# Expert weights of a mixture-of-experts block loaded from two DMA queues instead of one

## The chip, the cores and the metric

The kernel runs on one core of one Trainium2 chip. The metric is the device time of one execution in microseconds (us). Before the change it is 2190.94 us, the median of three runs (2189.0 to 2193.97 us).

## The reference, cut to what matters

The model is a two-layer hybrid transformer on 256 latent tokens and 256 context tokens of width 1024. The part that matters here is the mixture-of-experts block at the end of the second layer: eight experts, each with a gate, an up and a down matrix of float32, and each token goes to its two best experts.

```
logits = (t @ w_router)                      # t: 256 tokens x 1024
top_v, top_i = lax.top_k(logits, 2)
gates = softmax(top_v)
for e in range(8):
    w_e = sum(where(top_i == e, gates, 0))
    out = out + w_e[:, None] * ((silu(t @ wg[e]) * (t @ wu[e])) @ wd[e])   # wg, wu: 1024 x 3584; wd: 3584 x 1024
```

The three matrices of an expert hold 3 x 1024 x 3584 x 4 bytes, 44 MB; all eight experts hold 352 MB, and every expert's weights are loaded once in each execution.

## The kernel before, in words

The expert block is the last stage. It runs in waves, one wave per expert (eight here; a loop behind them handles further waves for an expert with more than 128 tokens, and it does not run with these inputs). A wave gathers up to 128 tokens of its expert by a matmul with a selection matrix (`gather`, L2373), computes gate and up (`gate_up`, matmuls at L2412), multiplies them on ScalarE and VectorE, turns the hidden rows into columns (`columns`, L2403), multiplies with the down matrix (`down`, L2462), and adds the result back to the tokens in the next wave (`scatter`, L2386). A register, `more`, says whether a wave has more than 64 tokens. If it has, TensorE runs the gate, up and down matmuls twice (two groups of 64 rows); such a wave is called double here, the others single.

Weights come in 24 chunks a wave, each 128 partitions of 3584 floats (1792 KB). Chunks 0 to 15 are gate (even) and up (odd) in turn: a pair of one gate and one up chunk covers half of the 1024 input rows ("part" 0 or 1) for 896 of the 3584 hidden columns (`p`, 0 to 3). In memory a gate or up chunk is 4 rows of 3584 bytes for each partition, 512 pieces in all. Chunks 16 to 23 are down chunks, in pairs of first and second halves, each 14336 bytes in one piece for each partition, 128 pieces in all.

The chunks go through a ring of eight slots (`expert_slot`, L411: chunk i lies in slot (i+3) mod 8), so four pairs are resident or under way. A chunk may be issued when the pair four places earlier has been multiplied: this is told by the semaphores `gu_mm` (part 0 of a `p` done), `e_grp` (part 1 done) and `dn_mm` (a down pair done). Both chunks of a pair wait for the same value. TensorE waits for both chunks of a pair before its first matmul with it (`arrive`, L2367, called for both in L2421 and L2454); each slot has its own arrival semaphore.

Before the change all chunks are issued by the sync engine (SP), in the order in which TensorE uses them, from `wave_loads` (L559 to L579; the gate and up issues are L575, the down issues L579). SP does nothing else in this stage but store the output at the end (L594). The program of GpSimd (POOL) ends with the neighbourhood attention (L722 to L730) before the expert block begins, and the program has no DMA issued by GpSimd.

Of the kernel before, what the change touches and what calls it, by code (L numbers as in the profile page):

```python
# [8 lines left out]
P = 128  # L9
# [16 lines left out]
E, FFE = 8, 3584  # L26
# [7 lines left out]
RING, REGIONS = 3, 7  # L34
GROUP = 448
RING_E, SLOT_E = 8, 8 * GROUP
# [49 lines left out]
def build(nc, A, out):  # L86
# [4 lines left out]
    with ctx:  # L91
# [9 lines left out]
        def sem(name):  # L101
            return ctx.enter_context(nc.semaphore(name))
# [157 lines left out]
        def begin(eng, me, stage):  # L260

            for e in WORKS:
                n = sum(s in WORKS[e] for s in STAGES[:STAGES.index(stage)])
                if e != me and n:
                    eng.wait_ge(done[e], n)
# [3 lines left out]
        arrived_e = [sem(f"expert_weights_arrived{i}") for i in range(RING_E)]  # L269
# [7 lines left out]
        first = {}  # L277
# [60 lines left out]
        def slot(i, shape):  # L338
            v = BIG[:, slot_of[i] * SLOT:slot_of[i] * SLOT + shape[0] * shape[1]]
            return v.rearrange("p (k n) -> p k n", k=shape[0])  # L340

        loads_before = [0] * RING
        counts, freed_by, last_in = [], [], [None] * RING
# [53 lines left out]
        def unit_parts(eng, key):  # L397

            u = unit_of[key]
            eng.wait_ge(split_l, u + 1)  # L400
            _, w, high, _, _ = units[u]
            return r12(high), r12(w)


        NGR, NPAIR = FFE // GROUP, FFE // (2 * GROUP)
        NUP, NDN = 2 * NPAIR, 2 * NPAIR
        NEC = 2 * NUP + NDN
# [3 lines left out]
        def expert_slot(i):  # L411

            at = (i + RING) % RING_E
            return at, BIG[:, at * SLOT_E:at * SLOT_E + SLOT_E]

        gu_mm, dn_mm = sem("gate_up_mm"), sem("expert_down_mm")
# [24 lines left out]
        def both(d, n):  # L441

            return 2 * (n - 1) + d + 1
# [14 lines left out]
        def pair(i, d, s):  # L458
# [16 lines left out]
        e_grp, e_silu, e_h, e_htr, e_htev, e_y, e_sc, e_add, e_zero = (sem(n) for n in (  # L475
            "group_mm", "expert_silu", "expert_h", "h_transposed", "h_columns", "y_ready", "scatter_mm", "scatter_added", "hidden_cleared"))
# [6 lines left out]

        block = ctx.enter_context(nc.Block())

        @block.sync
        def _(sp):

            def everywhere(ap, n):
                return bass.AP(tensor=ap.tensor, offset=0, ap=[[0, P], [1, n]])  # L490

            def load_ada_b(l):

                rows = A["ada_b"][l:l + 1, :].rearrange("o (g c n) -> (o c) g n", g=3, c=4)
                for r in range(2):
                    sp.dma_start(BADD[r:r + 97:32, :, :], rows).then_inc(s_bias, 16)

            def load_constants():

                sp.dma_start(CM[:, 1:, :].rearrange("p a b -> p (a b)"), A["masks"][:, P:]).then_inc(s_const, 16)  # L500
                sp.dma_start(CS[NOPE:NOPE + ROPE, :, :], A["rope"]).then_inc(s_misc, 16)
                sp.dma_start(WM[:, :], A["window"]).then_inc(s_misc, 16)
                sp.dma_start(DTB[:, 0, :], everywhere(A["ev_dt_bias"], 8)).then_inc(s_misc, 16)
                sp.dma_start(DTB[:, 1, :], everywhere(A["ev_a_log"], 8)).then_inc(s_misc, 16)
                sp.dma_start(GG[:, :], everywhere(A["ev_gdn_norm_g"], P)).then_inc(s_misc, 16)
                sp.dma_start(RW[:, :, :], A["od_router"][0].rearrange("(k p) n -> p k n", p=P)).then_inc(s_misc, 16)

            rpb = A["od_rpb"]

            def load_bias(i):  # L510

                hp, qt = N_PAIRS[i]
                if i >= NBIAS:
                    sp.wait_ge(att_max, len(M_ITEMS) + i - NBIAS + 1)
                if i >= 4:
                    sp.wait_ge(bias_in[i % 4], 64 * (i // 4))
                for a in range(2):
                    for r in range(2):
                        at = (2 * hp + a) * RPB_R * RPB_C + (WIN_R - 1 - (2 * qt + r)) * RPB_C + WIN_C - GRID_W
                        src = bass.AP(tensor=rpb.tensor, offset=at, ap=[[1, GRID_W], [RPB_C, ROWS], [1, GRID_W]])  # L520
                        sp.dma_start(BM[64 * r:64 * r + 64, i % NBIAS, a, :].rearrange("p (r k) -> p r k", r=ROWS),
                                     src).then_inc(bias_in[i % 4], 16)

            for i, (shape, source, _) in enumerate(stream):
                if first["qkv"] + 3 <= i < first["qkv"] + 6:
                    if i == first["qkv"] + 3:
                        begin(sp, None, "qkv")
                    for k in range(4):
                        load_bias(4 * (i - first["qkv"] - 3) + k)
                if i == first["up2"]:  # L530
                    sp.wait_ge(bias_zero, 2)
                    load_ada_b(1)
                if freed_by[i]:
                    sp.wait_ge(*freed_by[i])
                if i == first["out0"]:
                    sp.wait_ge(g_o, both(1, 2))
                if i == first["out0"] + 1:
                    sp.wait_ge(g_o, both(1, NT))
                if shape:
                    sp.dma_start(slot(i, shape), source).then_inc(arrived[slot_of[i]], 16)  # L540
                else:
                    for half in range(2):
                        sp.dma_start(slot(i, (KB, 512))[:, :, 256 * half:256 * half + 256],
                                     source[half]).then_inc(arrived[slot_of[i]], 16)
                if i == first["ada0_2"]:
                    sp.wait_ge(bias_zero, 1)
                    load_ada_b(0)
                if i == first["win1"]:
                    load_constants()

            for i in range(NBIAS, NP):
                load_bias(i)

            wg, wu = (A[n].rearrange("o e (b k p) n -> (o e) b p k n", b=2, p=P) for n in ("od_exp_wg", "od_exp_wu"))
            wd = A["od_exp_wd"].rearrange("o e (j p k) n -> (o e) j p (k n)", p=P, k=7)

            def wave_loads(w, e, first):  # L559

                for i in range(NEC):
                    if i >= RING_E:
                        p, part = (i - RING_E) // 4, (i - RING_E) // 2 % 2
                        sp.wait_ge(*((e_grp, NGR * w + 2 * p + 2) if part else (gu_mm, NPAIR * w + p + 1)))
                    elif not first:
                        sp.wait_ge(dn_mm, NPAIR * (w - 1) + i // 2 + 1)
                    elif i == 0:
                        begin(sp, None, "out1")
                    elif i >= RING_E - RING:
                        sp.wait_ge(*last_in[min(i - RING_E + RING, 1)])  # L570
                    at, dst = expert_slot(i)
                    if i < 2 * NUP:
                        cols = slice(2 * GROUP * (i // 4), 2 * GROUP * (i // 4) + 2 * GROUP)
                        src = (wg, wu)[i % 2][e, i // 2 % 2, :, :, cols]
                        sp.dma_start(dst.rearrange("p (k n) -> p k n", k=4), src).then_inc(arrived_e[at], 16)  # L575
                    else:
                        j = i - 2 * NUP
                        src = wd[e, j // 2, :, SLOT_E * (j % 2):SLOT_E * (j % 2) + SLOT_E]
                        sp.dma_start(dst, src).then_inc(arrived_e[at], 16)  # L579

            wave_loads(0, 0, True)
            for w in range(1, E):
                wave_loads(w, w, False)

            sp.wait_ge(rt_tab, 2)
            waves = sp.value_load(RI[0:1, 0:1], min_val=E, max_val=WAVES)
            with sp.If(waves > E):
                with sp.Fori(E, waves) as w:
                    e = sp.value_load(RI[0:1, bass.ds(w - E + 1, 1)], min_val=0, max_val=E - 1)
                    wave_loads(w, e, False)  # L590

            for t in range(2):
                sp.wait_ge(fin_ok, t + 1)
                sp.dma_start(out[0, t * P:t * P + P, :], X[:, t, :]).then_inc(s_out, 16)  # L594
            sp.wait_ge(s_out, 32)

        @block.gpsimd
        def _(pool):
# [129 lines left out]
            pool.wait_ge(bias_ok, NP)  # L728
            pool.wait_ge(att_pb, NP)
            pool.nop().then_inc(done["pool"], 1)  # L730

        @block.scalar
        def _(act):
# [1767 lines left out]
```

## Time and profile before

| | |
|---|---|
| Median of three runs | 2190.94 us |
| The profiled execution's own time | 2190.52 us |
| Its span, first to last instruction | 2188.7 us |
| Mean granted TensorE clock | 0.945 |
| PE busy | 1931.0 us (88%) |
| POOL busy | 423.1 us (19%) |
| Bytes moved by DMA | 482.30 MB, mean 220 GB/s |

PE is the matmul side of TensorE; SPq is the DMA queue of the sync engine. The page of the profile gives the busy time of each engine in 40 equal slices of the span, 54.7 us each, and below them the busy share of the 16 DMA engines and what they moved. A digit is a share in tenths, 9 is 90% or more. In the chain of waits each piece is what the last instruction was, at that time, waiting for: a piece of an engine, or a DMA from its issue to its landing. The expert block runs from about 1245 us to the end.

### The profile page before, as it was taken

The numbers are of one execution on the slowest core, as the hardware profiler recorded it, in microseconds if no ns is written. First come the engines' busy times: TensorE is split into PE (matmuls) and PEld (weight loads), VectorE is DVE, ScalarE is ACT, GpSimd is POOL, SyncE is SP. The second block draws the span as 40 slices with busy tenths as digits, with TensorE's granted clock in tenths as the row PEclk, the third lists the DMA queues.
The fourth block names the chain that finished last, engine by engine and source line by source line (L and its number), as shares of the span: only waits on it lengthen the run. The fifth ranks groups of instructions, "written<-read, shape, count | busy, mean of one in ns | idle before, by whom it ended". The sixth has DMA issues, their size and how long they took to land.

```text
span 2188.7 us, 23532 instructions
## 1 busy us (share of the span) xinstructions
PE 1931.0 (88%) x9741; PEld 1153.6 (53%) x9742; DVE 616.3 (28%) x1220; ACT 526.7 (24%) x859; POOL 423.1 (19%) x241
## 2 busy tenths in 40 slices
PE   4999679878699997996988888999988999998887
PEld 2787336776477775886865533343433333333332
DVE  3942547553300002443026321111111100211113
ACT  3322225442421211225226121111111110202021
POOL 0431450423234342434453000000000000000000
PEclk8998879998899998997999999999999999999999
DMA  8334000031245543224520689968999976999995
GB/s 325 136 147 157 1 0 1 1 116 39 77 157 202 181 154 154 77 96 108 143 68 30 244 349 413 359 256 339 419 405 419 398 305 266 385 416 408 416 409 240
DMA packets 147114, 482.30 MB, mean 220 GB/s; under 512 B 23284, under 2 KB 48229, under 8 KB 132661
## 3 DMA queue, kind: packets, MB, share of 16 engines
q1 hardware_dynamic: 146000, 477.82, 57.4%
q10 hardware_dynamic: 997, 2.75, 0.3%
q8 instruction: 95, 1.56, 0.3%
q14 instruction: 22, 0.18, 0.0%
HBM read 479.49 MB, written 1.05 MB: 220 GB/s over the span
## 4 chain that ended last, share of the span: by engine, by line
PE 55%; DMA 10%; DVE 5%; SPq 3%; ACT 2%; issue 1%; POOL 1%; DVEq 0%; ACTq 0%
PE PS L2412 18%; DMA BIG<-in_od_exp_wu 8%; PE PS L1891 8%; PE PS L1892 8%; PE PS L1893 8%; PE PS L2462 6%; SPq L575 3%; PE PS L2331 1%; DMA BIG<-in_od_exp_wd 1%; PE PS L2386 1%; PE PS L2403 1%; DVE HB L1267 1%; PE PS L1870 1%; PE PS L2377 1%; PE PS L2212 1%
## 5 line engine op out<-in xcount | busy, mean ns | idle before, releaser
L2412 PE MATMUL PS<-BIG,QB 128*64 128x448 f32 x2560 | 503.3, 551 | 40.2 <-DMA BIG<-in_od_exp_wu 22.4
L2412 PEld LDWEIGHTS PS<-BIG,QB 128*64 128x64 f32 x2560 | 186.3, 139 | 337.3 <-issue 328.1
L2462 PE MATMUL PS<-BIG,QB 128*64 128x512 f32 x1120 | 251.3, 607 | 19.9 <-issue 17.6
L616 POOL TENSOR_TENSOR BIG_parts<-BIG,QB_parts 128x2048 fp32r<-128x2048 f32 x33 | 152.6, 4627 | 281.1 <-ACT QB_parts L786 281.1
L2462 PEld LDWEIGHTS PS<-BIG,QB 128*64 128x64 f32 x1120 | 80.3, 140 | 184.9 <-issue 183.9
L616 POOL TENSOR_TENSOR BIG_parts<-BIG,BIG_parts 128x2048 fp32r<-128x2048 f32 (+1 forms) x28 | 126.0, 4500 | 247.2 <-ACT BIG_parts L786 247.2
L1892 PE MATMUL PS<-HB_parts,QB_parts 128*128 128x512 f32 x352 | 137.3, 390 | 0.0
L1892 PE MATMUL PS<-BIG_parts,BIG_parts 128*128 128x512 f32 (+1 forms) x336 | 127.4, 379 | 0.0
L1808 DVE TENSOR_TENSOR HB<-HB,PS 128x512 f32<-128x512 f32 x32 | 21.7, 687 | 311.5 <-PE PS L2386 310.4
L1891 PE MATMUL PS<-ZS_parts,BIG_parts 128*128 128x512 f32 (+1 forms) x240 | 92.5, 386 | 10.0 <-DVEq L1277 8.1
L1893 PE MATMUL PS<-BIG_parts 128*128 128x512 f32 (+1 forms) x256 | 96.1, 376 | 0.0
L1891 PE MATMUL PS<-YB_parts,BIG_parts 128*128 128x512 f32 (+1 forms) x240 | 90.5, 377 | 0.0
L1575 DVE TENSOR_TENSOR BIG<-BIG,PS 128x512 f32<-128x512 f32 x22 | 15.1, 687 | 255.1 <-ACT BIG L1055 255.1
L786 ACT ACTIVATE QB_parts<-BIG 128x2048 fp32r<-128x2048 f32 x33 | 63.1, 1911 | 94.3 <-PE PS L1893 90.3
L1817 DVE TENSOR_TENSOR MOD<-HB,PS 64x448 f32<-64x448 f32 x32 | 19.7, 614 | 232.0 <-ACT HB L1165 232.0
L1169 ACT ACTIVATE QB<-PS 128x896 f32<-128x896 f32 x32 | 29.4, 918 | 225.5 <-PE PS L2403 225.5
L1892 PE MATMUL PS<-HB_parts,BIG_parts 128*128 128x512 f32 (+1 forms) x224 | 82.7, 369 | 0.0
L1164 ACT ACTIVATE HB<-PS 64x448 f32<-64x448 f32 x64 | 34.6, 540 | 189.2 <-PE PS L2412 189.2
L1188 ACT ACTIVATE HB<-PS 64x512 f32<-64x512 f32 x20 | 11.8, 591 | 279.5 <-PE PS L2462 279.4
L1817 DVE TENSOR_TENSOR QB<-HB,PS 64x448 f32<-64x448 f32 x32 | 19.7, 614 | 195.2 <-ACT HB L1165 195.2
L1892 PEld LDWEIGHTS PS<-HB_parts,QB_parts 128*128 128x128 f32 x352 | 66.1, 188 | 13.3
L1581 DVE TENSOR_TENSOR BIG_parts<-BIG,BIG_parts 128x1024 fp32r<-128x1024 f32 x11 | 53.1, 4832 | 67.5 <-ACT BIG_parts L1063 67.5
(365 smaller groups left out, 2961.7 us busy)
## 6 DMA issues: line engine op xcount, KB each, us to landing
BIG<-in_od_exp_wg SPq DMA_DIRECT2D x64, 1792.0 KB, 19.1
BIG<-in_od_exp_wu SPq DMA_DIRECT2D x64, 1792.0 KB, 21.1
BIG<-in_od_exp_wd SPq DMA_DIRECT2D x64, 1792.0 KB, 21.7
BIG<-in_ada_w SPq DMA_DIRECT2D x24, 2048.0 KB, 8.0
BIG<-in_od_w_qkv SPq DMA_DIRECT2D x6, 2048.0 KB, 8.1
BIG<-in_ev_ffn_wg SPq DMA_DIRECT2D x11, 1024.0 KB, 8.7
BIG<-in_ev_ffn_wu SPq DMA_DIRECT2D x11, 1024.0 KB, 11.2
BIG<-in_ev_ffn_wd SPq DMA_DIRECT2D x5, 2048.0 KB, 8.8
```

What stands on the lines that cost most here:

```text
L575: sp.dma_start(dst.rearrange("p (k n) -> p k n", k=4), src).then_inc(arrived_e[at], 16)
L616: pool.tensor_tensor(r12(w), w, r12(high), ALU.subtract).then_inc(split_l, 1)
L786: act.activation(r12(high), w, ACT.Copy).then_inc(split_h, 1)
L1164: act.activation(SE[0:64, s % 2, :], PS[64:P, 2 + s % 2, 0:GROUP], ACT.Silu)
L1169: act.activation(HET[:, 7 * p:7 * p + 7, :].rearrange("p a b -> p (a b)"), PS[:, 4:6, :].rearrange("p a b -> p (a b)")[:, 0:7 * P], ACT.Co ...
L1581: dve.tensor_tensor(r12(v), v, r12(HHIGH[:, j % 2]), ALU.subtract).then_inc(h2_low, 1)
L1817: dve.tensor_tensor(to[64:P, :], SE[0:64, s % 2, :], PS[0:64, 2 + s % 2, 0:GROUP], ALU.mult)
L1891: mm(to, wl, mh, start=(k == 0), stop=False)
L1892: mm(to, wh, ml, start=False, stop=False)
L1893: last = mm(to, wh, mh, start=False, stop=(k == n_k - 1))
L2412: last = mm(PS[at:at + 64, bank, 0:GROUP], XG[:, 4 * part + k, r0:r0 + 64], wgu[u][:, k, GROUP * c:GROUP * c + GROUP], start=(part + k == ...
L2462: last = mm(PS[64 * n:64 * n + 64, bank, :], HET[:, 7 * q + k, r0:r0 + 64], halves_of[i][:, a, :], start=(q + k == 0), stop=(q == NPAIR - ...
```

## The change

The issuing function takes the engine that issues and the list of chunks that it issues. The sync engine issues the even chunks of each wave (gate chunks and first down halves), GpSimd, behind all its other work, the odd ones (up chunks and second down halves). The waits of each chunk, the slots, the order within each engine's own chunks and all of TensorE's waits are the same. The loop for further waves keeps both kinds on the sync engine.

```diff
+        def wave_loads(q, w, e, first, mine):
+            for i in mine:
...
+                    q.wait_ge(*((e_grp, NGR * w + 2 * p + 2) if part else (gu_mm, NPAIR * w + p + 1)))
+                elif not first:
+                    q.wait_ge(dn_mm, NPAIR * (w - 1) + i // 2 + 1)
+                elif i == mine[0]:
+                    begin(q, None, "out1")
+                elif i >= RING_E - RING:
+                    q.wait_ge(*last_in[min(i - RING_E + RING, 1)])
...
+                    q.dma_start(dst.rearrange("p (k n) -> p k n", k=4), src).then_inc(arrived_e[at], 16)
...
+                    q.dma_start(dst, src).then_inc(arrived_e[at], 16)
...
         @block.sync
...
-            wave_loads(0, 0, True)
-            for w in range(1, E):
-                wave_loads(w, w, False)
+            for w in range(E):
+                wave_loads(sp, w, w, w == 0, range(0, NEC, 2))
...
-                    wave_loads(w, e, False)
+                    wave_loads(sp, w, e, False, range(NEC))
...
         @block.gpsimd
...
             pool.nop().then_inc(done["pool"], 1)
+            for w in range(E):
+                wave_loads(pool, w, w, w == 0, range(1, NEC, 2))
```

## Rows read from the trace of the kernel before

**Rows 1.** The page, 40 slices: DMA engines' busy share and GB/s.

```profile
DMA  8334000031245543224520689968999976999995
GB/s 325 136 147 157 1 0 1 1 116 39 77 157 202 181 154 154 77 96 108 143 68 30 244 349 413 359 256 339 419 405 419 398 305 266 385 416 408 416 409 240
```

**Rows 2.** The chain of waits: start us, length us, what, through the expert block.

```profile
1325.49 22.49 DMA BIG<-in_od_exp_wu
1348.24 12.25 PE PS L2412 x64
...
1458.70 48.22 PE PS L2462 x224
1506.92 6.01 PE PS L2412 x32
...
1682.69 24.84 DMA BIG<-in_od_exp_wu
1707.79 12.25 PE PS L2412 x64
...
1818.26 48.22 PE PS L2462 x224
1866.47 6.01 PE PS L2412 x32
...
2138.87 27.23 DMA BIG<-in_od_exp_wd
2166.61 7.95 PE PS L2462 x28
```

**Rows 3.** Stretches: busy us by engine, PEclk, DMA share, GB/s.

```profile
core 0: us, PE busy (x) PEld busy (x) DVE busy (x) ACT busy (x) POOL busy (x), PEclk, DMA share, GB/s
10.00:15.00 5.00, 2.69 (x13) 0.78 (x17) 0.29 (x1) 1.50 (x2) 0.00 (x0) 1.00 1.01 422
1300.00:1310.00 10.00, 10.00 (x57) 4.27 (x57) 1.24 (x2) 2.00 (x3) 0.00 (x0) 1.00 1.04 431
1460.00:1470.00 10.00, 10.00 (x50) 3.42 (x48) 0.11 (x1) 0.00 (x0) 0.00 (x0) 1.00 0.35 149
1591.00:1646.00 55.00, 45.15 (x212) 18.71 (x210) 8.69 (x16) 10.27 (x15) 0.00 (x0) 0.97 1.03 405
1820.00:1830.00 10.00, 10.00 (x50) 3.40 (x48) 0.00 (x0) 0.00 (x0) 0.00 (x0) 1.00 0.31 129
1510.00:1707.00 197.00, 174.20 (x860) 72.75 (x856) 32.75 (x64) 31.63 (x48) 0.00 (x0) 0.97 1.02 413
1872.00:2166.00 294.00, 256.62 (x1258) 101.89 (x1254) 53.83 (x100) 48.05 (x73) 0.00 (x0) 0.97 1.01 408
```

**Rows 4.** The page, DMA issues: count, KB each, median us to landing.

```profile
BIG<-in_od_exp_wg SPq DMA_DIRECT2D x64, 1792.0 KB, 19.1
BIG<-in_od_exp_wu SPq DMA_DIRECT2D x64, 1792.0 KB, 21.1
BIG<-in_od_exp_wd SPq DMA_DIRECT2D x64, 1792.0 KB, 21.7
```

**Rows 5.** Timeline of SP's issues: start us, us, engine, line, operation.

```profile
1470.91 0.38 SPq L575 DMA_DIRECT2D BIG<-in_od_exp_wg  x1
1471.34 0.78 SPq L575 DMA_DIRECT2D BIG<-in_od_exp_wu  x1
...
1600.37 4.33 SPq L575 DMA_DIRECT2D BIG<-in_od_exp_wg  x1
```

**Rows 6.** The page, DMA queues: packets, MB, share of 16 engines.

```profile
q1 hardware_dynamic: 146000, 477.82, 57.4%
q10 hardware_dynamic: 997, 2.75, 0.3%
```

**Rows 7.** Timeline of POOL: its last work.

```profile
1191.15 3.10 POOL L725 TENSOR_SCALAR BIG<-BIG,RT 128x512 f32<-128x512 f32 x2 [2.02 <-DVE RT L1638]
```

**Rows 8.** The page, costliest groups: POOL's longest instruction, mean ns behind the bar.

```profile
L616 POOL TENSOR_TENSOR BIG_parts<-BIG,QB_parts 128x2048 fp32r<-128x2048 f32 x33 | 152.6, 4627 | 281.1 <-ACT QB_parts L786 281.1
```

More of the change, by code:

```diff
@@ L484, in build @@
         block = ctx.enter_context(nc.Block())
+        wg, wu = (A[n].rearrange("o e (b k p) n -> (o e) b p k n", b=2, p=P) for n in ("od_exp_wg", "od_exp_wu"))
+        wd = A["od_exp_wd"].rearrange("o e (j p k) n -> (o e) j p (k n)", p=P, k=7)
+        def wave_loads(q, w, e, first, mine):
+            for i in mine:
+                if i >= RING_E:
+                    p, part = (i - RING_E) // 4, (i - RING_E) // 2 % 2
+                    q.wait_ge(*((e_grp, NGR * w + 2 * p + 2) if part else (gu_mm, NPAIR * w + p + 1)))
[5 more added lines that the diff above has]
+                    q.wait_ge(*last_in[min(i - RING_E + RING, 1)])
+                at, dst = expert_slot(i)
+                if i < 2 * NUP:
+                    cols = slice(2 * GROUP * (i // 4), 2 * GROUP * (i // 4) + 2 * GROUP)
+                    src = (wg, wu)[i % 2][e, i // 2 % 2, :, :, cols]
+                    q.dma_start(dst.rearrange("p (k n) -> p k n", k=4), src).then_inc(arrived_e[at], 16)
+                else:
+                    j = i - 2 * NUP
+                    src = wd[e, j // 2, :, SLOT_E * (j % 2):SLOT_E * (j % 2) + SLOT_E]
+                    q.dma_start(dst, src).then_inc(arrived_e[at], 16)
         @block.sync
@@ L554, in _ @@
                 load_bias(i)
[L556 to L579, printed above, removed]
-            wave_loads(0, 0, True)
-            for w in range(1, E):
-                wave_loads(w, w, False)
+            for w in range(E):
+                wave_loads(sp, w, w, w == 0, range(0, NEC, 2))
             sp.wait_ge(rt_tab, 2)
```

## The prediction

> **What bounds the kernel now.** The change touches the expert block alone, so I read the 40 slices of the page first. From the 25th slice on the DMA row stands at 9, with two dips to 6 or 7, and GB/s lies between 256 and 419 until the last slice [rows 1]. Next the chain of waits in that block [rows 2]: it changes hands. A double wave is TensorE's: from 1348.24 to 1506.92 the chain is matmuls (48.22 us of down alone), so 158.7 us, and the same again from 1707.79 to 1866.47. Around them the chain is a DMA: the first pair of a double wave is waited for (issue at 1325.49, 22.49 us; issue at 1682.69, 24.84 us), and so is the last down chunk of the kernel (27.23 us, landing at 2166.10). Then the stretches [rows 3]: between these places the DMA engines are full. From 1510 to 1707 their share is 1.02 at 413 GB/s, from 1872 to 2166 1.01 at 408. Inside the double waves there is slack: 0.35 at 1460 and 0.31 at 1820.
>
> So the block is, in turn: transfers until 1348, TensorE until 1507, transfers until 1707, TensorE until 1866, transfers until 2166, then 22.6 us of tail (2188.7 - 2166.1).
>
> A chunk is 1792 KB, 1.835 MB [rows 4]. Gate and up chunks alone go at 405 GB/s (1591 to 1646, [rows 3]), which is 1.835 MB / 405 GB/s = 4.53 us each. In a stretch of down chunks alone (1300 to 1310) it is 431 GB/s, 4.26 us. A wave of 16 and 8 is 106.6 us of transfers, and a single wave cannot be faster than that.
>
> **The change, part by part.** SP loses 96 issues, POOL gets 96. POOL's last work before them ends at 1191.15 + 3.10 = 1194.25 us [rows 7], ahead of the first expert issue, and its program has nothing behind the issues, so the waits added to POOL hold up nothing else. On SP the stores at the end come behind the loads as before.
>
> *Issue time saved: 0 us.* An issue on a queue with room takes 0.38 to 0.78 us, one on a full queue 4.33 us [rows 5]. The 4.33 us is SP waiting for room behind four or five chunks already queued, about the time of one chunk. It is not what holds the transfers up, since the DMA engines are busy in the same stretch (1.03, [rows 3]). Halving the issues of SP shortens a wait that costs nothing.
>
> *Bytes: 0 us.* The same 192 chunks pass the same 16 engines. Their rate is a question of its own. The trace has one full stretch with two queues: at 10 to 15 us, when ScalarE's queue (q10, [rows 6]) and SP's both run, the share is 1.01 at 422 GB/s [rows 3]. One queue alone with large pieces reaches 431. Two queues show no gain there, and I take none. The bounds are 405 GB/s for all of it and 431 GB/s for the gate and up chunks as well; the latter is the third rival.
>
> *Order: this costs.* Before, chunks landed strictly in the order of use. Now two streams share the engines, and TensorE needs both chunks of a pair. If both streams advance evenly, each pair is complete when it was before: its bytes and all bytes ahead of it have moved. If one stream leads by n chunks, n chunks that are needed later have moved ahead of the late half, and each pair is complete n chunks, n x 4.53 us, later. In the full stretches that alone costs nothing, because all bytes still move at the full rate and what is late for one pair is early for the next. It costs where transfers hand over to TensorE: at the first pair of each double wave (1348 and 1707, [rows 2]), from where 158.7 us of matmuls follow with nothing to catch up in. A chunk is issued only when TensorE has freed its slot, so everything behind shifts too. That is 4.53 us for each chunk of lead, twice.
>
> At the end of the kernel the last byte lands when all are moved, whatever the lead. But a lead makes the last pairs complete closer together. Before, the down pairs come every 8.5 us and TensorE takes 6.2 us for one (7.95 for the last, [rows 2]), so it is always ready. With a lead of one chunk the third pair comes one chunk later, 4.3 us ahead of the last byte, and its 6.2 us end 1.9 us behind it: 1.9 us. With a lead of three the four pairs come every 4.3 us, and three times 6.2 us of work against 12.9 us of arrivals leave 5.7 us.
>
> *How large the lead is.* The trace has no DMA issued by POOL, so I bound it. POOL may take as long as SP, 0.38 us [rows 5], and the lead is nothing; or it may prepare a chunk as slowly as its longest instruction, 4.63 us [rows 8], and whenever the engines restart from slack the gate chunk has a start of up to 4.3 us, one chunk. Two things amplify it. A gate or up chunk is 512 pieces of 3584 bytes, a down chunk 128 pieces of 14336. If the engines alternate piece by piece, the stream that is already in its down chunks moves four times the bytes of the one still in gate and up, and a lead of a quarter chunk becomes a whole one; when the leader enters the next gate chunks first, the same ratio gives most of that back. And the engines may not alternate evenly at all. The ceiling is the ring: four slots for each stream, one of which holds the half that TensorE waits for, so three chunks. Between zero and three I take one, the value that POOL's slow bound gives without any amplification: 4.53 + 4.53 + 1.9 = 11.0 us. Faster order than before is excluded, since landing in the order of use is already the best for a consumer in that order.
>
> In the stretches of slack (0.31 to 0.35) a later issue by POOL is covered: TensorE needs 12 us or more for a pair there, against 9.1 us for the transfer, and three pairs lie ahead.
>
> The sum is made against the profiled execution's own 2190.52 us, which is 0.4 us off the median of the three runs: 2190.5 + 11.0 = 2201.5 us.
>
> **The rivals.** *Even streams.* POOL issues as fast as SP and the engines share evenly; nothing moves: 2190.5 us. For it: queues are rarely empty, so most of POOL's delay lies under chunks already queued (landing takes 19.1 to 21.7 us from the issue, [rows 4]). Against: after each double wave the engines restart from slack.
>
> *One stream goes first.* If the engines serve one queue's whole chunk before they look at the other, that stream fills its four slots and the other trails by three chunks throughout. At both hand-overs 3 x 4.53 = 13.6 us, at the end 5.7 us: 32.9 us, 2223.4 us. For it: nothing in this trace shows two queues with long backlogs on both sides. Against: the short two-queue stretch at 10 to 15 us kept its full rate, which fits either way. The Trainium skill speaks for this case: "DMA: Bandwidth & Descriptors", section "Queues, rings and completion order", says that each DMA engine takes turns between queues by the packet, and that a packet may bundle many descriptors (up to 64). By that rule a POOL chunk, 32 pieces on each of 16 engines, could pass as one packet against single pieces of SP's; no row here shows it.
>
> *Higher rate (the other side).* Two queues could keep the engines busier between small pieces, so that gate and up chunks move at the 431 GB/s of the large ones: 4.53 - 4.26 = 0.27 us for each of 16, 4.3 us a wave. The full stretches (about 60 us before 1348, 197 and 294) are 551 / 106.6 = 5.2 waves, so 22 us: 2168 us with no lead, 2180 with a lead of one. For it: the gap between 405 and 431 is real and goes with the piece size. Against: the DMA share is already above 1.0 with one queue. It decides if the saving exceeds 11.0 / (5.2 x 16) = 0.13 us a chunk, that is from 417 GB/s on.
>
> *POOL too slow.* If POOL needs more than the 9.06 us in which a pair is moved, its issues become the bound; at 12 us a chunk a single wave would be 144 us instead of 106.6, about 190 us in all. Against: that would be over twice its longest instruction [rows 8].
>
> **How the numbers follow.** Lead of one chunk, from half a chunk to two (5 to 22 us): 0.41. Even streams: 0.21. One stream first: 0.20. Higher rate: 0.14. POOL too slow: 0.04. I predict 2201.5 us; the forecast's own range is 2196 to 2212. The range that holds 8 in 10 goes up over the case of one stream first, to 2225, and down past the even streams to 2185, where it takes in a partial gain in rate and leaves out the full one. A measurement of this kernel tells about 0.2% (4.4 us) from no change. Faster by more than that: 0.14; within it: 0.22 (the even streams and the low end of the forecast); slower: 0.64.
>
> **What would show it.** Right: gate chunks land some us ahead of the up chunks of the same pair (or the reverse) by a steady interval of a chunk; the double waves start later than 1348 and 1707 by 4 to 5 and 9 to 10 us with an unchanged 158.7 us each; the full stretches keep 405 to 413 GB/s. A GB/s figure above 415 in the gate and up stretches, or one that falls with the DMA share below 0.95 while TensorE waits, would make the prediction wrong: the first by the rate, the second by POOL's issue time.

## The result, and the profile after

The changed kernel takes 2206.55 us (median of four runs, 2205.25 to 2209.64) against 2192.45 us before in the same comparison. The ratio is 1.0067, 95% interval 1.0048 to 1.0086: slower by 10.5 to 18.9 us. The profiled execution spans 2203.8 us, 15.1 us more than before.

The DMA queues and issues of the page after, to be read beside [rows 4, 6] (queue, kind: packets, MB, share; then count, KB each, median us to landing):

```profile
q1 hardware_dynamic: 107600, 301.65, 37.5%
q0 software_dynamic: 22016, 176.17, 19.5%
...
BIG<-in_od_exp_wg SPq DMA_DIRECT2D x64, 1792.0 KB, 23.8
BIG<-in_od_exp_wu POOLq DMA_DIRECT2D x64, 1792.0 KB, 13.2
BIG<-in_od_exp_wd SPq DMA_DIRECT2D x32, 1792.0 KB, 21.5
BIG<-in_od_exp_wd POOLq DMA_DIRECT2D x32, 1792.0 KB, 12.8
```

POOL's chunks take a queue of their own, q0, and land in 13 us where SP's of the same pairs take 22 to 24. The two are issued 0.3 us apart, so by these medians POOL's stream leads by about 10 us, over two chunks of 4.53 us. The lead is not steady: of the pair issued at 1335 SP's chunk took 11.9 us and POOL's 13.3, of the pair issued at 1695.70 it was 22.7 against 13.5, and of one issued between 1640 and 1647 31.2 against 13.1. Two rows of the timelines show the issues of the first of these pairs (start us, us):

```profile
1335.76 0.76 POOL L505 DMA_DIRECT2D BIG<-in_od_exp_wu  x1 [11.02 <-PE PS L2464]
```

```profile
1335.49 0.38 SPq L505 DMA_DIRECT2D BIG<-in_od_exp_wg  x1
```

POOL needs 0.76 us where SP needs 0.38; that is no cause for a lead of POOL. The cause stands in the DMA view of a stretch. First 1605 to 1625 us, when both queues hold gate and up chunks, then 1556 to 1564, when POOL is already in its down chunks and SP still in gate chunks (packets, MB, share of 16 engines):

```profile
q0 software_dynamic: 794, 5.35, 66.0%
q1 hardware_dynamic: 792, 2.75, 35.6%
```

```profile
q0 software_dynamic: 198, 2.61, 77.3%
q1 hardware_dynamic: 221, 0.78, 24.3%
```

The engines take turns by the packet: 794 against 792. But a packet of POOL's up chunks holds two of the 3584-byte pieces (5.35 MB / 794 is 6.7 kB, completions counted in) and one of SP's holds one, so POOL gets two thirds of the bytes. In the second stretch a POOL packet is a down piece of 14336 bytes, and POOL gets 77%. Here the Trainium skill ("DMA: Bandwidth & Descriptors", section "Queues, rings and completion order") is borne out in its rule of turns by the packet. The many descriptors that it lets a packet bundle (up to 64) were not seen: two pieces of 3584 bytes made a packet here.

Where it is paid shows in the chain of waits after, to be read beside [rows 2] (start us, us, what):

```profile
1283.87 30.78 DMA BIG<-in_od_exp_wg
1314.95 8.98 PE PS L2414 x32
...
1329.29 24.18 PE PS L2464 x112
1353.47 12.03 PE PS L2414 x64
1365.50 3.65 PE PS L2388 x8
...
1463.72 48.22 PE PS L2464 x224
1511.93 6.01 PE PS L2414 x32
...
1713.69 4.89 issue
1718.58 14.54 PE PS L2414 x64
...
1831.33 48.22 PE PS L2464 x224
1879.54 6.01 PE PS L2414 x32
```

Before, the chain in front of the first double wave was an up chunk of that wave (issued 1325.49). Now it is a gate chunk of the wave in front of it, 30.78 us from issue to landing. While SP's gate chunks crept, POOL's halves of the down chunks went past them; when the last gate chunk came, all the down chunks were there soon after it, and TensorE had the whole down stage, 24.18 us of matmuls, before it without a wait. The point from which TensorE sets the pace has moved to an earlier place, by a stage. At the second hand-over it is the first pair of the double wave that is late: the 4.89 us that the chain calls issue end 0.2 us behind the landing of SP's gate chunk, issued at 1695.70 and 22.7 us on its way, where POOL's up chunk of that pair took 13.5 us.

The rate has not changed, to be read beside [rows 3]:

```profile
1605.00:1625.00 20.00, 15.17 (x68) 5.45 (x66) 2.76 (x4) 4.13 (x5) 1.51 (x2) 1.00 1.02 406
1718.00:1730.00 12.00, 11.42 (x50) 4.29 (x52) 0.00 (x0) 0.00 (x0) 0.00 (x0) 0.78 1.02 403
```

For sizes smaller than the scatter of whole executions I measure inside the block. The gather before the first wave is G; the `scatter` of a wave follows its first group of matmuls; the chain of each profile shows both. Before and after:

```profile
1243.61 6.19 PE PS L2377 x32
...
1360.49 3.65 PE PS L2386 x8
...
1512.93 3.65 PE PS L2386 x8
...
1720.04 3.65 PE PS L2386 x8
...
1872.49 3.65 PE PS L2386 x8
```

```profile
1240.57 6.12 PE PS L2379 x32
...
1365.50 3.65 PE PS L2388 x8
...
1517.95 3.65 PE PS L2388 x8
...
1733.12 3.65 PE PS L2388 x8
...
1885.56 3.65 PE PS L2388 x8
```

From G to the scatter of the first double wave it is 116.88 us before and 124.93 after (+8.05); across that wave 152.44 both times; to the scatter of the second 207.11 and 215.17 (+8.06); across it 152.45 and 152.44; from there to the end of the span 316.21 and 318.24 (+2.0). Together +18.1 us in the block.

Not all of the first two differences is late landing: part of each is TensorE's clock. At the first hand-over the last group of gate and up matmuls in front of the down stage ran right behind a wait of 10.70 us (after; then the same group before, from the chain, and both stretches, with PEclk as the third number from the end):

```profile
1314.95 8.95 PE L2414 MATMUL PS<-BIG,QB 128*64 128x448 f32 x32 [10.70 <-DMA BIG<-in_od_exp_wg]
```

```profile
1307.32 6.19 PE PS L2412 x32
```

```profile
1314.95:1323.93 8.98, 8.98 (x33) 3.03 (x33) 1.24 (x2) 1.08 (x2) 0.00 (x0) 0.69 0.99 420
```

```profile
1307.30:1313.50 6.20, 6.20 (x34) 2.25 (x33) 1.24 (x2) 2.00 (x3) 0.00 (x0) 1.00 0.99 417
```

The granted clock was 0.69 of full speed there (a mix of the 1.2 and 2.4 GHz levels) and full before, and the group took 2.8 us more. From there to the double wave nothing waits for a DMA any more, so the 2.8 us arrive in full: of the +8.05, 5.3 are late landing. At the second hand-over the first matmuls of the double wave took 14.54 us where they took 12.25 [rows 2], at 0.78 from 1718 to 1730, behind the 4.89 us of idle time; before, TensorE had idled 1.03 us there and the clock was full (1.00 from 1708 to 1720). So of the +8.06, 5.8 are late landing and 2.3 clock.

The block begins 3.0 us earlier after, and in the eleven profiles of kernels that differ in GpSimd's and SP's expert loads alone G lies between 1240.6 and 1246.3, so those 3.0 us are scatter, and 18.1 - 3.0 is the 15.1 of the spans.

### The profile page after: what moved, and what is told of

It reads as the page before. It is cut to its first block, busy times and chain, and to the rows that moved or that the text cites. A ratio compares the mean times of both kernels' runs of the same rounds, so it can differ in the third digit from the quotient of the medians.

```text
span 2203.8 us, 23534 instructions
## 1 busy us (share of the span) xinstructions
PE 1932.5 (88%) x9741; PEld 1152.7 (52%) x9742; DVE 616.3 (28%) x1220; ACT 527.2 (24%) x859; POOL 489.0 (22%) x337
## 3 DMA queue, kind: packets, MB, share of 16 engines
q0 software_dynamic: 22016, 176.17, 19.5%
## 4 chain that ended last, share of the span: by engine, by line
PE 57%; DMA 12%; DVE 5%; ACT 2%; issue 1%; POOL 1%; SPq 0%; DVEq 0%; ACTq 0%
PE PS L2414 16%; DMA BIG<-in_od_exp_wg 12%; PE PS L2464 10%; PE PS L1893 8%; PE PS L1894 8%; PE PS L1895 7%; PE PS L2333 1%; PE PS L1872 1%; PE PS L2405 1%; DVE HB L1269 1%; PE PS L2379 1%; PE PS L2214 1%; PE PS L2388 1%; PE PS L2319 0%; PE PS L2308 0%
## 5 line engine op out<-in xcount | busy, mean ns | idle before, releaser
L2414 PE MATMUL PS<-BIG,QB 128*64 128x448 f32 x2560 | 516.4, 562 | 74.4 <-DMA BIG<-in_od_exp_wg 63.5
L2464 PE MATMUL PS<-BIG,QB 128*64 128x512 f32 x1120 | 242.1, 593 | 0.0
L505 POOL DMA_DIRECT2D BIG<-in_od_exp_wu x64 | 48.4, 756 | 594.4 <-PE PS L2414 324.3
L1577 DVE TENSOR_TENSOR BIG<-BIG,PS 128x512 f32<-128x512 f32 x22 | 15.1, 688 | 257.3 <-ACT BIG L1057 257.3
L509 POOL DMA_DIRECT2D BIG<-in_od_exp_wd x32 | 17.2, 538 | 309.6 <-PE PS L2414 309.6
L1894 PEld LDWEIGHTS PS<-HB_parts,QB_parts 128*128 128x128 f32 x352 | 66.1, 188 | 13.3
## 6 DMA issues: line engine op xcount, KB each, us to landing
BIG<-in_od_exp_wd SPq DMA_DIRECT2D x32, 1792.0 KB, 21.5
BIG<-in_od_exp_wd POOLq DMA_DIRECT2D x32, 1792.0 KB, 12.8
```

The source lines that it names most:

```text
L505: q.dma_start(dst.rearrange("p (k n) -> p k n", k=4), src).then_inc(arrived_e[at], 16)
L1894: mm(to, wh, ml, start=False, stop=False)
L2414: last = mm(PS[at:at + 64, bank, 0:GROUP], XG[:, 4 * part + k, r0:r0 + 64], wgu[u][:, k, GROUP * c:GROUP * c + GROUP], start=(part + k == ...
L2464: last = mm(PS[64 * n:64 * n + 64, bank, :], HET[:, 7 * q + k, r0:r0 + 64], halves_of[i][:, a, :], start=(q + k == 0), stop=(q == NPAIR - ...
```

## The experiments

All times are against the kernel before on the same chip. The columns "first", "second" and "end" are the three differences inside the block just defined, each from one profile, and "block" their sum with the double waves. Differences of some 2 us lie within what one profile scatters: all by GpSimd keeps the order of use and has +2.2 in "second", of which 1.5 are the clock (its first matmuls there took 13.78 us, where 12.25 is full speed).

| Kernel | median us (before) | ratio, 95% interval | first | second | end | block |
|---|---|---|---|---|---|---|
| changed kernel | 2206.55 (2192.45) | 1.0067, 1.0048 to 1.0086 | +8.05 | +8.06 | +2.0 | +18.1 |
| all by GpSimd | 2191.78 (2188.96) | 1.0015, 1.0005 to 1.0025 | -0.2 | +2.2 | -0.9 | +1.0 |
| lead 1 | 2196.61 (2188.96) | 1.0028, 1.0014 to 1.0042 | -0.1 | +3.5 | +2.1 | +5.5 |
| lead 2 | 2201.26 (2188.96) | 1.0051, 1.0034 to 1.0068 | +6.6 | +6.1 | -1.9 | +10.7 |
| lead 1 at hand-overs | 2191.27 (2188.96) | 1.0003, 0.9989 to 1.0017 | +0.2 | 0.0 | +4.8 | +5.0 |
| lead 1 elsewhere | 2209.57 (2191.03) | 1.0087, 1.0070 to 1.0104 | +8.1 | +8.5 | +0.1 | +16.7 |
| swapped | 2208.85 (2191.03) | 1.0079, 1.0063 to 1.0096 | +8.2 | +8.2 | +3.5 | +19.8 |
| SP and ScalarE | 2190.78 (2191.03) | 0.9999, 0.9987 to 1.0011 | +0.9 | +2.4 | -1.4 | +1.9 |
| lead 1, down only | 2195.29 (2190.21) | 1.0023, 1.0013 to 1.0033 | +3.2 | +1.2 | +1.4 | +5.7 |
| lead 1, gate and up only | 2198.38 (2190.21) | 1.0031, 1.0017 to 1.0045 | +4.5 | +3.2 | +1.2 | +8.9 |

**All by GpSimd.** One queue again, POOL's.

```diff
-            for w in range(E):
-                wave_loads(sp, w, w, w == 0, range(0, NEC, 2))
...
-                wave_loads(pool, w, w, w == 0, range(1, NEC, 2))
+                wave_loads(pool, w, w, w == 0, range(NEC))
```

Expected:

> All 192 expert chunks are issued by GpSimd in the order of use; SP issues none. Lead theory (POOL's stream runs ahead of SP's, and the lead is paid where transfers hand over to TensorE): there is one stream again and it is in the order of use, so the time goes back to that before, 2192 us, within 4 us. Slow-queue theory (a chunk issued by GpSimd costs more than one issued by SP, 14 us for 96 of them): twice as many chunks, twice the loss, about 2221 us.

The block loses 1.0 us, and the median 2.8. The interval leaves out zero (1.1 to 5.5 us slower), but that is for 192 chunks: a chunk issued by GpSimd costs next to nothing by itself, and the order of use, whoever keeps it, saves most of the loss. The slow-queue theory, at 2221 us, is out.

**Lead 1 and lead 2.** A wait in front of each of POOL's chunks caps the lead (`lead` is 1 or 2 in POOL's call and absent in SP's).

```diff
+                n = NEC // 2 * w + i // 2 - lead if lead else -1
+                if n >= 0:
+                    wn, j = n // (NEC // 2), 2 * (n % (NEC // 2))
+                    q.wait_ge(arrived_e[expert_slot(j)[0]], 16 * (NEC // RING_E) * wn + 16 * (j // RING_E + 1))
                 at, dst = expert_slot(i)
```

> As the changed kernel, but GpSimd issues the odd chunk of a pair only when the even chunk of the pair one place earlier has landed, so POOL's stream is ahead by one chunk at most. Lead theory: at most one chunk at each hand-over and mostly less, because the cap is on the issue and POOL's chunk then shares the engines with SP's: 2192 to 2198 us, and the first double wave starts within 2 us of the time before, counted from the first matmuls of the block. Slow-queue theory: the same 96 chunks plus a wait for a landing in front of each, so no less than the 2206.5 us of the changed kernel.

> The same with the even chunk of the pair two places earlier, so POOL is ahead by two chunks at most. Lead theory: between the lead of one and the changed kernel, about half of the loss: 2198 to 2204 us. Slow-queue theory: no less than 2206.5 us.

Both in their ranges: the loss in the block goes 5.5, 10.7, 18.1 with the cap at one, two and none. The cap of one overshoots: TensorE now waits for POOL's up chunks, as the waits of PE in that run show (engine line, releaser: us, times, longest), where in the changed kernel it was the gate chunks, 63.5 us.

```profile
PE PS L2418 <- DMA BIG<-in_od_exp_wu: 52.1, 15, 7.4
```

```profile
PE PS L2414 <- DMA BIG<-in_od_exp_wg: 63.5, 18, 10.7
```

**Lead 1 at hand-overs, and lead 1 elsewhere.** The same wait under a condition on the pair.

```diff
-                if n >= 0:
+                if n >= 0 and any(12 * d - 4 <= n + 1 < 12 * d + 2 for d in (1, 4)):
```

```diff
-                if n >= 0:
+                if n >= 0 and not any(12 * d - 6 <= n + 1 < 12 * d + 3 for d in (1, 4)):
```

> The cap of one chunk is put on 12 of GpSimd's 96 chunks only: those of the last four pairs before each double wave and of its first two pairs. Hand-over theory (a lead costs nothing in a full stretch, only at the first pair of a double wave and a little at the end): both hand-over terms go and the loss at the end stays, 2194 to 2199 us. Rival, a lead that costs in every pair alike: an eighth of the loss goes, about 2205 us.

> The counterpart of the run with the cap at the hand-overs: POOL is held to a lead of one chunk for all pairs but those around the two hand-overs (from six pairs before the first pair of a double wave to two behind it), where it is free; 78 of its 96 chunks carry the wait. Hand-over theory: POOL builds its lead anew just where it is paid, so most of the loss stays: from the gather of the block on, the start of the first double wave is 5 to 8 us late and that of the second another 3 to 8 us; the time is 2199 to 2206 us. Rival, a lead that costs in every pair alike: four fifths of the loss go, 2195 us.

These two settle where the lead is paid. With 12 chunks of 96 held, both hand-over terms are gone (+0.2 and 0.0) although POOL runs ahead everywhere else and TensorE still waits 53.2 us for gate chunks in all. With 77 held (the first chunk of all, counted in the 78, has no pair ahead of it to wait for) and those around the hand-overs free, the full 8.1 and 8.5 us are back. The marks of both chains, held first, then free:

```profile
1244.03 6.26 PE PS L2383 x32
...
1361.09 3.65 PE PS L2392 x8
...
1513.53 3.65 PE PS L2392 x8
...
1720.61 3.65 PE PS L2392 x8
```

```profile
1242.35 6.14 PE PS L2383 x32
...
1367.30 3.65 PE PS L2392 x8
...
1519.74 3.65 PE PS L2392 x8
...
1735.36 3.65 PE PS L2392 x8
```

The medians missed their ranges by 2.7 and 3.6 us, below in the first (2191.3 for 2194 to 2199) and above in the second (2209.6 for 2199 to 2206). The first hand-over term of the second was at the top of what was expected, and the second above it by half a microsecond.

**Swapped.** SP's range of chunks becomes `range(1, NEC, 2)` and POOL's `range(0, NEC, 2)`.

> GpSimd issues the gate chunks and first down halves, SP the up chunks and second halves. Lead theory with the lead in POOL's queue: the same loss as the changed kernel, 2203 to 2210 us, and now TensorE waits for up chunks instead of gate chunks. Rival, the lead lies in the gate and up matrices (where they lie in memory): the waits stay on the gate chunks, or the loss goes.

The same loss, and TensorE waits for up chunks (47.6 us) and, as far as the profile names what it waited for, no gate chunk (25.4 us of its idle time in front of these matmuls have no releaser shown). The lead belongs to the queue.

**SP and ScalarE.**

```diff
...
-            for w in range(E):
-                wave_loads(pool, w, w, w == 0, range(1, NEC, 2))
...
+            wave_loads(act, 0, 0, True, (1, 3))
...
-            with act.Fori(0, waves) as w:
-                more = act.value_load(RIB[0:1, bass.ds(w, 1)], min_val=0, max_val=1)
+            for w in range(E):
+                more = act.value_load(RIB[0:1, w:w + 1], min_val=0, max_val=1)
...
                 for p in range(NPAIR):
+                    wave_loads(act, w, w, False, (4 * p + 9,))
...
                     silu(2 * p + 1)
+                    wave_loads(act, w, w, False, (4 * p + 11,))
...
                 hidden_columns(NPAIR - 1)
+                if w + 1 < E:
+                    wave_loads(act, w + 1, w + 1, False, range(1, RING_E, 2))
```

> The odd chunks are issued by ScalarE in place of GpSimd, at the points of its program where the slot has just come free (its loop over the waves is written out, and the loop for further waves, which does not run with these inputs, is left out of ScalarE's program). Both queues are then hardware queues whose records hold one piece of 3584 bytes each. Theory that the lead comes from the record size (POOL's records hold two pieces, so turns taken by the record give POOL twice the bytes): the two streams advance evenly and the loss inside the block is 0 to 3 us, with some us more for ScalarE's issues ahead of its own work: 2191 to 2198 us, and the bytes of the two queues in a full gate and up stretch stand near 1 to 1. Rival, any second queue lets the streams drift apart: the loss of the changed kernel, 2204 to 2210 us.

Two streams of equal packets, and the loss is gone: 1.9 us in the block, ratio 0.9999, the median 0.2 us under its range. The DMA view of 1610 to 1630 us in that run (q10 is ScalarE's queue):

```profile
q1 hardware_dynamic: 1164, 4.06, 51.4%
q10 hardware_dynamic: 1162, 4.04, 51.0%
```

Packets and bytes are even, and TensorE waits 35.9 us in all for gate and up chunks (22.4 before, 63.5 in the changed kernel). Nor is it a later issue by ScalarE that keeps the streams level: in 62 of the 64 gate and up pairs of its trace the two chunks are issued within 0.2 us. So a second queue does not by itself cost anything; a queue whose packets have another size does.

**Lead 1 on the down chunks only, and on the up chunks only.** The wait's condition becomes `(n + 1) % 12 >= 8`, then `< 8`.

> The cap of one chunk on GpSimd's down halves of every wave only (32 of its 96 chunks); its up chunks are free. Theory that two ratios build the loss (2 to 1 in bytes while both queues move gate and up chunks, 4 to 1 while POOL is in down chunks of 14336-byte records and SP still in gate chunks of 3584): the second ratio is gone and the lead that the first builds stays, so a third to a half of the loss in the block is left, 6 to 9 us: 2196 to 2200 us. Rival, the first ratio alone makes the loss: 2205 us or more.

> The cap of one chunk on GpSimd's up chunks only (64 of its 96); its down halves are free. Same theory: POOL enters the down chunks with less than one chunk of lead, so the 4 to 1 ratio has little to act on: 0 to 4 us are left in the block, 2190 to 2195 us. Rival, the 4 to 1 ratio makes the loss by itself: half of it or more stays, 2198 us or more.

With POOL's down halves held, 5.7 of 18.1 us are left (a little under the range), so about two thirds of the loss hang on POOL's down halves running free, which is where its 14336-byte packets share the engines with SP's 3584-byte ones. POOL issues in order, so the cap holds back the up chunks behind them too, and the part of the 4 to 1 ratio alone is not shown. The second run was a miss, 8.9 us where 0 to 4 were expected: that is half of the loss, and the median of 2198.38 lies where the rival put it, 2198 or more. But its cap overshoots as in the run with a lead of one (TensorE waits 52.2 us for up chunks), and then SP leads into the down chunks (SP's land 18.9 us from their issue, POOL's 24.7, in the medians; in the changed kernel 21.5 and 12.8); so it does not decide for the rival either, nor say what POOL's down halves would do behind a stream that is level. That stays open.

**Long pieces.** From the kernel before: what would raise the rate, if queues don't?

```diff
-                        cols = slice(2 * GROUP * (i // 4), 2 * GROUP * (i // 4) + 2 * GROUP)
-                        src = (wg, wu)[i % 2][e, i // 2 % 2, :, :, cols]
+                        cols = slice(4 * GROUP * (i // 8), 4 * GROUP * (i // 8) + 4 * GROUP)
+                        src = (wg, wu)[i % 2][e, i // 2 % 2, :, 2 * (i // 4 % 2):2 * (i // 4 % 2) + 2, cols]
-                        sp.dma_start(dst.rearrange("p (k n) -> p k n", k=4), src).then_inc(arrived_e[at], 16)
+                        sp.dma_start(dst.rearrange("p (k n) -> p k n", k=2), src).then_inc(arrived_e[at], 16)
```

> The kernel before, one SP queue, in the order of use, but each gate and up chunk takes 2 rows of 7168 contiguous bytes for each partition in place of 4 rows of 3584: the same bytes over a wave, each chunk with other rows and columns than TensorE assumes, so the expert outputs are those of shuffled weights; it stands for the rate alone. Theory that each contiguous piece costs a fixed time on an engine (141.6 ns for 3584 bytes at 405 GB/s and 532 ns for 14336 at 431 give 11.5 ns for each piece): 422 GB/s in gate and up stretches, 0.18 us less for each of 16 chunks in 5.2 waves, 15 us less, about 2176 us. Rival, two pieces in a longer record are as slow as in GpSimd's records of 7168 bytes, which moved no faster: no change, 2191 us.

It takes 2182.26 us against 2189.77, ratio 0.9963 (0.9950 to 0.9975). A stretch of its gate and up chunks:

```profile
1600.00:1640.00 40.00, 36.64 (x167) 14.96 (x165) 8.70 (x16) 8.18 (x12) 0.00 (x0) 0.92 1.01 419
```

That is 419 GB/s where the kernel before has 405. Half of the expected gain came (7.5 of 15 us): in the block 7.2, of which 5.8 fall behind the second double wave, so the estimate of 5.2 full waves was too high; that TensorE is then near the transfers' pace ahead of the double waves is likely, and not tested. A kernel that computes with such chunks needs another order of TensorE's groups, with twice the accumulators open at once; that wasn't tried. No version that computes the reference beat the kernel before: its nearest, SP with ScalarE, equals it.

## Why the prediction was right, and where its sizes were off

**Issue time, 0 us: right.** SP's issues hardly block any more (median 0.37 us, longest 2.9) and nothing got faster, since the transfers are what is full.

**Bytes and rate, 0 us: right.** 406 GB/s with two queues, 405 with one [rows 3], 405 to 406 with SP and ScalarE as well. The rival of a higher rate is out.

**Order of use; a lead costs where transfers hand over to TensorE: right in mechanism.** The runs with the cap at the hand-overs alone and elsewhere alone show it. Right too that the double waves keep their length, but for the clock: from their first matmul they took 158.5 and 161.0 us, where it was 158.7 twice. They began 5.2 and 10.8 us later than 1348 and 1707 (1353.47 and 1718.58), near the 4 to 5 and 9 to 10 of the prediction, but only because the block began 3.0 us earlier; counted from G it is 8.3 and 13.8. The steady interval of a chunk between the landings of a pair did not come: in the three pairs above POOL's chunk landed from 1.7 us behind SP's to 18 us ahead. The place was described too narrowly: I had the late pair as the first of the double wave. That holds at the second hand-over. At the first it is the last gate pair of the wave in front, after which TensorE has the down stage to itself.

**The size of the lead: near by luck; the clock was left out.** The step "between zero and three I take one, the value that POOL's slow bound gives without any amplification" failed twice over. POOL isn't slow: its issue takes 0.54 to 0.76 us, and POOL's stream leads instead of trailing. And the amplification, named and then valued at nothing, is the cause: bytes per packet at 2 to 1 and 4 to 1. Each hand-over cost 8.05 us, not 4.53. Late landing alone is 5.3 and 5.8 us of them, 1.2 and 1.3 chunks, so that the one chunk came near is luck: it was taken from a delay that POOL does not have. The rest, 2.8 and 2.3 us, is a term that the sum did not have: after a longer idle time at each hand-over (10.70 us, and 4.89 where it was 1.03) TensorE's next matmuls ran at a lower granted clock (0.69 and 0.78).

**The end, 1.9 us: 2.0 measured**, but this term scatters between -1.9 and +4.8 us over the runs in the table, so its agreement says little.

**The sum.** 11.0 us predicted; 18.1 in the block, and 14.1 (10.5 to 18.9) between the medians. Slower, as forecast, and inside the range. The 18.1 are 5.3 + 5.8 of late landing, 2.8 + 2.3 of clock and 2.0 at the end; that the first two add up to the 11.0 predicted for two hand-overs and the end together is chance. *Even streams* is what SP with ScalarE shows. *One stream goes first* (13.6 us at each hand-over) is out: in a full stretch SP's queue still moved a packet for every one of POOL's.

## What to carry to other kernels

When transfers are the bound and one queue already keeps the DMA engines full, ask what a second queue can still change: here the rate stayed at 405 to 406 GB/s, and only the order in which chunks land was another. The two queues shared the engines by the packet (794 against 792), so compare their bytes per packet: if they differ, the stream with small packets falls behind, and everything that needs a chunk of each waits for it. The delay is paid where a stretch bound by transfers ends in one bound by an engine, so look for the loss there, and hold the leading stream there if two queues must stay. Count the clock behind a longer idle time as well (2.3 and 2.8 us here). For the rate itself, longer contiguous pieces are what moved it.

## What the runs showed of the hardware that was not expected

- A load issued by GpSimd with pieces of 3584 bytes went out in packets of two pieces (16384 packets of 7168 bytes for 64 chunks fit the q0 count of 22016 with 4096 for the down halves and 16 for each of 96 completions), while SP's and ScalarE's went out one by one (38400 packets fewer on q1 for the 96 chunks that left it: 32768 pieces, 4096 and 1536).
- The longer packets were no faster: all chunks by GpSimd moved at 406 GB/s in a gate and up stretch, as SP's single pieces did; memory runs of 7168 bytes moved at 419.
- An issue of a 1792 KB chunk took GpSimd 0.75 us for 512 pieces and 0.54 us for 128.
